# Attention in units of 512 tokens and one key head, projections between the blocks, and the table casts in new places

### What does this kernel compute?

```python
xn = rms_norm(x, ln1_g)
u_s5, q, k, v, gate_logits = split(xn @ w_in)        # 1024 -> 512, 1024, 256, 256, 2048
g_s5, g_attn = split(sigmoid(gate_logits + b_gate))
y_s5 = s5_mixer(u_s5, ...) @ w_s5_branch             # scan, GELU, GLU

# attention: 16 query heads, 4 key heads, head size 64, window 128
q = rms_norm(q, q_norm_g); k = rms_norm(k, k_norm_g) # over each head's 64
for each block of 128 queries (16 of them), keys of this block and the one before:
    s = q @ k.T / 8 + t5_bias, masked to 0 <= distance < 128
    p = exp(s - m) / (sum(exp(s - m)) + exp(sink - m))
    out = p @ v
y_attn = out @ w_attn_branch

h = x + (g_s5 * y_s5 + g_attn * y_attn) @ w_out
xn2 = rms_norm(h, ln2_g)
# PEER: top 16 of 16,384 experts for each of 8 heads; u and v tables of 16384 x 1024
out = h + sum over chosen experts of gate * gelu(xn2 . u[e]) * v[e]
```

### What does the change do?

- Attention is cut into 16 units: 512 tokens (outer loop) and one key head (inner loop), with four blocks each. All key heads' k, v, bias and mask are kept in the on-chip memory. The three projection items of the next unit are placed between the four blocks of this one; v is projected for 512 tokens and all key heads ahead of every fourth unit.
- The value operand has a 65th column of ones, so that the product of weights and values gives the row sum with it. The operands are swapped: queries are now the rows of the result. The inverse is a reciprocal of 128x4 on VectorE, and the result is transposed by TensorE and copied by ScalarE.
- Scores use one pair of banks instead of two; the weights of q, k and v are loaded in the GLU stage, ahead of its casts.
- Of the 64 table casts, 16 instead of 28 are issued in attention, four in the merge, 16 in the heads as before, and the last eight beside the first 48 steps of the expert pass, which waits for them at its 96th load.
- In the last stage the head's output matmuls use banks 2 and 3 (shared with the key scores) instead of 4 and 5 (shared with the maps), and heads 4 to 15 come every 10 steps instead of every 8.

The core of the diff:

```diff
-            eng.dma_start(out=dst[r0:r0 + 4], in_=src[r0:r0 + 4]).then_inc(cast_done, 16)
+            eng.dma_start(out=dst[r0:r0 + 4], in_=src[r0:r0 + 4]).then_inc(cast_done if i < 48 else cast_late, 16)
...
+                    for a in range(4):
+                        e.dma_start(out=w_q[:, :, a * 256:(a + 1) * 256], in_=w_in_v[:, :, 512 + a * 256:768 + a * 256]).then_inc(wqkv_in[a], 16)
+                        for dup in range(2):
+                            e.dma_start(out=w_k[:, :, a, dup * 64:(dup + 1) * 64],
+                                        in_=w_in_v[:, :, 1536 + a * 64:1600 + a * 64]).then_inc(wqkv_in[a], 16)
+                        if a == 0:
+                            e.dma_start(out=w_v, in_=w_in_v[:, :, 1792:2048]).then_inc(wv_in, 16)
...
+                    for i in range(16):
+                        e.wait_ge(p_done, 4 * i + 1)
+                        cast_tables(e, 20 + i)
...
+                    def scores(B):
+                        c, a, n = block(B)
+                        if B % 4 == 0:
+                            e.wait_ge(qk_out, outs(3 * (B // 4 + 1)))
+                        if B:
+                            e.wait_ge(sc_add, adds(B))
+                        for kb in keys(B):
+                            kb0 = (n - 1 + kb) * 128
+                            for j in range(2):
+                                ins = e.matmul(P[kb][:, j * 256:(j + 1) * 256], lhsT=kT[:, a, kb0:kb0 + 128],
+                                               rhs=qbd[B // 4 % 2][:, j, B % 4, :], start=True, stop=True)
+                        ins.then_inc(sc_mm, 1)
+
+                    for B in range(-4, NBK + 1):
+                        it = item(B)
+                        if it:
+                            m, u, i = it
+                            c, a = u // 4, u % 4
+                            if u < 4 and i == 0:
+                                e.wait_ge(wqkv_in[a], 48)
+                            bank = 2 + m % 2
+                            free(bank)
+                            lhs = w_k[:, :, a, :] if i == 2 else w_q[:, :, a * 256 + i * 128:a * 256 + (i + 1) * 128]
                             for k in range(8):
+                                ins = e.matmul(P[bank][:], lhsT=lhs[:, k, :], rhs=xnT[:, k, c * 512:(c + 1) * 512], start=k == 0, stop=k == 7)
                             ins.then_inc(qk_mm, 1)
+                            done[bank] = (qk_out, outs(m + 1) if i < 2 else outs(m + 1))
+                        elif B % 16 == 15 and B < NBK - 1:
+                            c = (B + 1) // 16
+                            if c == 0:
+                                e.wait_ge(wv_in, 16)
+                            for h in range(2):
+                                bank = 2 + h
+                                free(bank)
+                                for bb in range(2):
+                                    blk = 4 * c + 2 * h + bb
+                                    for k in range(8):
+                                        ins = e.matmul(P[bank][:, bb * 256:(bb + 1) * 256], lhsT=xnT[:, k, blk * 128:(blk + 1) * 128],
+                                                       rhs=w_v[:, k, :], start=k == 0, stop=k == 7)
+                                ins.then_inc(v_mm, 1)
+                                done[bank] = (v_out, 2 * c + h + 1)
+                        if 0 <= B + 1 < NBK:
+                            scores(B + 1)
+                        if 0 <= B < NBK:
+                            c, a, n = block(B)
+                            e.wait_ge(p_done, B + 1)
+                            if B % 16 == 0:
+                                e.wait_ge(v_out, 2 * (c + 1))
+                            if B >= 2:
+                                e.wait_ge(ob_ok, B - 1)
+                            for hh in range(4):
+                                for kb in keys(B):
+                                    ins = e.matmul(P[4 + B % 2][:, hh * 65:(hh + 1) * 65], lhsT=PTs[B % 2][:, kb, hh * 128:(hh + 1) * 128],
+                                                   rhs=v_all[:, n - 1 + kb, a, :], start=kb == keys(B)[0], stop=kb == 1)
+                            ins.then_inc(av_mm, 1)
+                        if it:
+                            e.wait_ge(qk_sq, m + 1)
+                            if m:
+                                e.wait_ge(rs_done, m)
+                            e.matmul(P[6][:], lhsT=blk1_bf[:], rhs=sq[m % 2][:], start=True, stop=True).then_inc(ms_mm, 1)
+                        if 0 <= B - 1:
+                            e.wait_ge(ob_ok, B)
+                            if B >= 2:
+                                e.wait_ge(ao_out, B - 1)
+                            for j in range(2):
+                                t0 = (B - 1) % 4 * 256 + j * 128
+                                ins = e.transpose(out=PT[:, t0:t0 + 128], in_=ob[(B - 1) % 2][:, j * 128:(j + 1) * 128], identity=id_bf[:])
+                            ins.then_inc(at_tr, 1)
...
+                    for B in range(-4, NBK + 1):
+                        it = item(B)
+                        if it:
+                            m = it[0]
+                            e.wait_ge(qk_mm, m + 1)
+                            e.activation(out=sq[m % 2][:], in_=P[2 + m % 2][:], func=AF.Square).then_inc(qk_sq, 1)
+                        elif B % 16 == 15 and B < NBK - 1:
+                            c = (B + 1) // 16
+                            for h in range(2):
+                                e.wait_ge(v_mm, 2 * c + h + 1)
+                                e.copy(out=v_all[:, 4 * c + 2 * h:4 * c + 2 * h + 2, :, 0:64],
+                                       in_=P[2 + h][:].rearrange("p (b a n) -> p b a n", b=2, a=4)).then_inc(v_out, 1)
+                        if 0 <= B + 1 < NBK:
+                            n = B + 1
+                            k0 = keys(n)[0]
+                            e.wait_ge(sc_add, adds(n + 1))
                             if n >= 2:
+                                e.wait_ge(av_mm, n - 1)
+                            e.activation(out=PTs[n % 2][:, k0:2, :], in_=tmpS[n % 2][:, k0:2, :], func=AF.Exp).then_inc(p_done, 1)
+                        if it:
+                            e.wait_ge(ms_mm, m + 1)
+                            if m >= 2:
+                                e.wait_ge(qk_out, outs(m - 1))
+                            sca.did(e.activation(out=rs[m % 2][:], in_=P[6][:], func=AF.Ln, scale=1.0 / 64, bias=epsc[:, 0:1]))
+                            sca.hold(e)
+                            e.activation(out=rs[m % 2][:], in_=rs[m % 2][:], func=AF.Exp, scale=-0.5).then_inc(rs_done, 1)
+                        if 0 <= B - 1:
+                            c, a, n = block(B - 1)
+                            e.wait_ge(at_tr, B)
+                            t0 = (B - 1) % 4 * 256
+                            e.copy(out=aoT[:, 2 * a:2 * a + 2, n * 128:(n + 1) * 128],
+                                   in_=PT[:, t0:t0 + 256].rearrange("p (j q) -> p j q", j=2)).then_inc(ao_out, 1)
...
+                    for B in range(-4, NBK):
+                        if 0 <= B + 1 < NBK:
+                            n = B + 1
+                            a = block(n)[1]
+                            if n % 4 == 0 and n < 16:
+                                e.wait_ge(bm_done, a + 1)
+                            e.wait_ge(sc_mm, n + 1)
                             if n >= 2:
+                                e.wait_ge(p_done, n - 1)
+                            for kb in keys(n):
+                                e.tensor_tensor(out=tmpS[n % 2][:, kb, :], in0=P[kb][:], in1=BM[:, a, kb * 512:(kb + 1) * 512],
+                                                op=ALU.add).then_inc(sc_add, 1)
+                        if 0 <= B:
+                            a = block(B)[1]
+                            o4 = P[4 + B % 2][:, 0:260].rearrange("p (h n) -> p h n", h=4)
+                            e.wait_ge(av_mm, B + 1)
+                            if B:
+                                e.wait_ge(ob_ok, B)
+                            e.tensor_tensor(out=dn[:], in0=o4[:, :, 64], in1=esink[:, 4 * a:4 * a + 4], op=ALU.add).then_inc(den, 1)
+                            e.wait_ge(den, 2 * B + 1)
+                            e.reciprocal(out=dn[:], in_=dn[:]).then_inc(den, 1)
+                            e.wait_ge(den, 2 * B + 2)
+                            if B >= 2:
+                                e.wait_ge(at_tr, B - 1)
+                            e.tensor_tensor(out=ob[B % 2][:].rearrange("p (h n) -> p h n", h=4), in0=o4[:, :, 0:64],
+                                            in1=dn[:].unsqueeze(2).to_broadcast([128, 4, 64]), op=ALU.mult).then_inc(ob_ok, 1)
+                        it = item(B)
+                        if it:
+                            m, u, i = it
+                            c, a = u // 4, u % 4
+                            e.wait_ge(rs_done, m + 1)
```

(30 more changed lines are left out.)

### What did one profiled run look like?

The page is one execution under the profiler, slowest core; times in us unless marked ns, Lnnn a source line. Parts: engine busy times, 40 slices in busy tenths (PEclk is TensorE's granted clock), DMA queues, the critical chain, the costliest instruction groups (busy, mean ns, idle before and its releaser), DMA issues.

```text
span 3688.1 us, 51492 instructions; the slowest of 8 cores (3658.8 to 3688.1 us)
## 1 busy us (share of the span) xinstructions
PE 2742.3 (74%) x14758; PEld 1361.4 (37%) x14992; DVE 2429.9 (66%) x6029; ACT 1147.3 (31%) x1792; POOL 480.1 (13%) x446
## 2 busy tenths in 40 slices
PE   2424955455485644437888899999989999999998
PEld 1311421222232433323433444444444444444444
DVE  6665335444511478986999899999989888533333
ACT  4411234444411333331333333333323333311111
POOL 3321020000021111120111102110121011000000
PEclk8756976788587867659999999999999999999999
DMA  4268899542415755547655677676677666776664
GB/s 107 63 94 117 109 118 113 78 57 46 80 46 128 180 146 157 140 137 240 189 169 182 198 234 243 205 216 216 206 232 225 215 209 194 242 229 192 188 193 141
DMA packets 357391, 597.26 MB, mean 162 GB/s; under 512 B 42928, under 2 KB 187568, under 8 KB 342576
## 3 DMA queue, kind: packets, MB, share of 16 engines
q1 hardware_dynamic: 313856, 424.53, 37.3%
q0 software_dynamic: 43264, 169.43, 24.2%
HBM read 570.32 MB, written 185.07 MB: 205 GB/s over the span
## 4 chain that ended last, share of the span: by engine, by line
PE 39%; DVE 16%; issue 5%; DMA 5%; ACT 2%; SPq 1%; POOL 1%; DVEq 0%; ACTq 0%; POOLq 0%
PE P L1403 18%; PE P L1393 18%; DMA s_sb<-sd 2%; PE P L1377 2%; DVE hbuf L1611 2%; DVE hbuf L1593 1%; DVE two L1574 1%; DVE trin L1561 1%; DVE E L1574 1%; DVE oh L1547 1%; DMA sd<-Uall 1%; DMA two<-sk_b 1%; DVE E L1577 1%; PE P L1344 1%; DVE two L1577 1%
## 5 line engine op out<-in xcount | busy, mean ns | idle before, releaser
L1403 PE MATMUL P<-hbuf 128*128 128x512 bf16 x3922 | 962.4, 385 | 109.0 <-DVE hbuf L1611 86.8
L1393 PE MATMUL P<-xgo,Uall 128*128 128x512 bf16 x4096 | 976.4, 382 | 17.6 <-DMA Uall<-ub 17.5
L1468 ACT ACTIVATE late<-P 128x512 bf16<-128x512 f32 x512 | 305.9, 597 | 1111.4 <-PE P L1393 1089.3
L1403 PEld LDWEIGHTS P<-hbuf 128*128 128x128 bf16 x4096 | 399.6, 99 | 610.7 <-issue 154.5
L1393 PEld LDWEIGHTS P<-xgo,Uall 128*128 128x128 bf16 x4096 | 394.3, 98 | 460.1 <-issue 30.5
L1593 DVE TENSOR_TENSOR hbuf<-late,wq 128x512 bf16<-128x512 bf16 x512 | 237.7, 464 | 293.3 <-ACT late L1468 281.1
L1456 ACT CAST stg<-P 128x512 bf16<-128x512 f32 x512 | 275.7, 592 | 482.5 <-PE P L1377 482.4
L1611 DVE TENSOR_TENSOR hbuf<-P,hbuf 128x512 f32<-128x512 f32 x476 | 327.0, 687 | 115.3 <-PE P L1403 113.6
L1281 POOL TENSOR_TENSOR oh<-oh,idxf 128x2048 bf16<-128x2048 bf16 x32 | 132.5, 4139 | 368.5 <-DVE oh L1544 328.7
L871 PE MATMUL P<-PTs,ones_bf 128*128 128x512 bf16 x116 | 52.1, 542 | 161.8 <-ACT PTs L904 161.8
L1290 POOL DMA_DIRECT2D mapd<-stg x64 | 36.1, 564 | 959.3 <-ACT stg L1456 957.9
(11 more groups left out here) (230 smaller groups left out, 3670.1 us busy)
## 6 DMA issues: line engine op xcount, KB each, us to landing
Uall<-ub SPq DMA_DIRECT2D x512, 256.0 KB, 3.5
hbuf<-vb SPq DMA_DIRECT2D x512, 256.0 KB, 4.3
mapd<-stg POOLq DMA_DIRECT2D x64, 1024.0 KB, 5.8
wq<-mapd SPq DMA_DIRECT2D x64, 1024.0 KB, 6.7
ub<-peer_u POOLq DMA_DIRECT2D x32, 1024.0 KB, 11.8
vb<-peer_v POOLq DMA_DIRECT2D x32, 1024.0 KB, 11.6
sd<-Uall SPq DMA_DIRECT2D x16, 1024.0 KB, 6.0
s_sb<-sd SPq DMA_DIRECT2D x16, 1024.0 KB, 8.7
```

The costliest lines, as they stand in the source:

```text
L1393: ins = e.matmul(P[S % 2][:], lhsT=Ub[S % NU][:, k * 128:(k + 1) * 128], rhs=xg[g % 2][:, :, k, :], start=k == 0, stop=k == 7)
L1403: ins = e.matmul(P[2 + p.n % 2][:], lhsT=Wb[:, t % 16, (p.o // 2) * 128:(p.o // 2 + 1) * 128], rhs=Vb[:, t % 16, (p.o % 2) * 512:(p.o % 2 ...
L1468: e.activation(out=Ab[S % 3], in_=P[S % 2][:], func=AF.Gelu).then_inc(gel, 1)
```

### How long did it take before?

| | before |
|---|---|
| time, median of 3 runs | 3690.84 us (3688.24 to 3977.92) |
| the profiled execution | 3689.63 us, span 3688.1 us |
| TensorE busy | 2742.3 us, 74% |
| VectorE busy | 2429.9 us, 66% |
| ScalarE busy | 1147.3 us, 31% |
| GpSimd busy | 480.1 us, 13% |
| granted TensorE clock, mean of the core | 0.872 |

### What was expected?

The prediction took attention to be bound by a chain of hand-overs, with VectorE's loop setting the new steps. It summed 3690 - 150 (attention) - 15 (banks) + 5 (casts) = 3530 us and predicted 3525 us, range 3465 to 3590.

### Faster or slower?

Faster: a run takes 2.5% less time than it did.

The changed kernel takes 3590.5 to 3598.0 us against 3686.3 to 3690.8 us: the ratio is 0.9745 with a 95% interval of [0.9716, 0.9773], so it is 2.5% faster, by some 94 us. (All times here are of executions whose two dies ran at the same clock; disturbed ones are left out.) The forecast was 3525 us with a range of 3465 to 3590 us.

The account below looks back on a forecast made before the run.

Parts of the forecast that it names:

- The stage is a chain of hand-overs: Attention: no engine busy half the time; after the change VectorE's loop sets 5.9 us steps, sixteen units taking 331 us.
- The stage goes from 533 to about 380 us: Attention: projections beside three of every four blocks and dropped wide operations give back 150 us or so.
- prologue, v and waits: Attention: prologue, v and waiting for weights and mask add about 45 us to the sixteen units' 331 us.
- the counter-case: Attention: no overlap, nothing saved; mask and bias queued behind weights and casts start it 30 us late; 3720 us, no separate chance.
- Moving the head's banks: Last stage: separating head and map banks removes part of TensorE's 55.5 us residual-sum wait, 15 us at most.
- The moved casts: Merge and first steps of the last stage: twelve casts taken from attention may cost a few us by contention, 5 us.

### Why was the prediction wrong?

The main cause of the measured gain is the shorter attention block. The stage fell from 552.4 to 366.1 us. With the projections (three for each unit of four blocks) put back ahead of the blocks, and so without the overlap, it took 406.7 us: 146 us of the 186 remain, and a block's step is 2.62 us there against 5.12 us before (64 blocks: 160 us). The row sums from a column of ones need a reciprocal of 128x4 (0.18 us) and one multiplication (0.42 us) where the kernel before had an add of 0.68 us, two activations of 0.61 and 0.63 us for which VectorE waited 1.95 us, and four multiplications that took 1.25 us together. The placement of projections between the blocks gives the other 41 us. With that add and the two activations put back into the changed kernel, a block with no projection beside it took 4.52 us instead of 2.62: the wide inverse is 1.90 of the 2.50 us. Over the whole overlapped stage it cost 73 us, 1.14 us for a block, so the two gains are not independent: beside a projection, part of the old cost is hidden.

Point by point:

- The stage is a chain of hand-overs; VectorE's loop sets a step with a projection beside the block, 5.9 us; a unit of four blocks takes 20.7 us, sixteen 331 us. The chain and the total are right: the 64 blocks ran from 531 to 863 us, 332 us in all, and in a step of 5.46 us VectorE's adds, the exponential, the projection's two activations and the scaling follow one another. The parts are less exact and partly cancel. Steps with a projection took 5.1 to 6.1 us, most steps without one 3.4 to 4.9 and not 3.0, and the 332 us hold three of the four projections of v, where a step took 10.6 to 11.2 us, while the forecast had counted v outside. The premises were a little off too: a block before took 5.12 us and not 4.8 (77 us are 15 steps and not 16), and one engine was busy over half of the stage, TensorE with 287 of 552 us.
- The stage goes from 533 to about 380 us and gives back 150 us. Here the stage's own length was mis-sized. It was 552 us, counted from its first load, and became 366 us: 186 us and not 150. The forecast counted the stage before from 475 to 1008 us, where it ran from 460.8 to 1013.2, which is 19 us more, and allowed 45 us for prologue, v and waits where 34 stood outside the blocks.
- Nothing in the sum stood for the end of the GLU stage, the one before attention; queueing of weights and casts was named only in the counter-case, as 30 us and as a late start of mask and bias. That is the main step that failed: a term put at nothing measured 42 us (35 on the mean of eight cores). With 7 MB of attention weights ahead of twelve casts the last cast landed 49.1 us after its issue instead of 8.1, the stage ended only then, and all engines stood still from about 460 to 502.7 us. With four casts moved to attention it started at 463.0 us and the kernel took 3542.6 and 3559.6 us.
- Moving the head's banks takes away part of TensorE's wait of 55.5 us for the residual sum, 15 us at most. Wrong in sign: head and route grew by 18.8 us on the slowest core and by 10.5 on the mean of eight. That wait did go, but VectorE's wait for the heads' output matmuls rose from 59.5 to 101.8 us. With the old banks alone put back the stretch took 526.3 us, no more than the 532.4 us of the change, though the expert pass behind it took 18 us more. The wider spacing that comes with the banks put the last head's matmuls and scores at 1494 to 1516 us, right ahead of the first expert matmul at 1536.7 us. With banks, spacing, four casts of the GLU stage and the eight late casts all undone the stretch took 516.5 us. Of this, banks and spacing are the likely cause, since undoing the late casts alone left it at 531.9 us; but the pass then grew by 6 us, so both together cost the last stage about 9 us (5 on the mean of cores), and spacing by itself was not measured.
- The moved casts may cost a few us by contention, 5 us in the sum. Mis-sized: the expert pass and its end grew by 24 us. Without the eight casts beside it the pass took 1999.2 us instead of 2025.1 and the end 23.0 instead of 27.1 us. In the first 400 us of the pass TensorE waited 41.4 us for loads of the u table (16.7 before), which landed in 7.5 instead of 4.1 us.

The sum with what was measured: -186 + 42 + 3 + 19 + 20 + 4 = -98 us (the two spans differ by 99 us) against the -160 us of the forecast. The gain in attention was larger than forecast and hid part of the terms that were missing. With the side changes undone (banks, spacing, and the places of the casts) the kernel took 3516.7 to 3521.2 us, near the 3525 us that had been forecast for the whole; that is chance, as attention gave 36 us more than forecast, and the 15 us that the banks were to give did not come.

### What carries over to other kernels?

A table of stage lengths before and after, each from its first load to that of the next stage, shows in one look whether a gain in one stage is paid back in others; taken on all cores, it also shows which differences are only those between cores. Here background copies were free only while their queue had run empty by the end of the stage: look at the time from issue to landing of the last one, not at the issuing engine's busy time, before more bytes are put ahead of it. In a loop that several engines pass in turn, first shorten what the loop waits for; placing other work in its gaps was worth a quarter of that here, and cost banks, memory and transfers that were moved elsewhere.

### What did the runs show of the hardware?

- A small operation in place of a wide one saved more than its own time: the two wide activations took 1.24 us, but VectorE waited 1.95 us for them. They stood behind the next block's exponential of 1.06 us on ScalarE, and the first began 0.51 us after its input was there. Where no exponential stood ahead (the last block of the changed kernel with the two activations put back) the wait was 1.55 us.
- With the casts in GpSimd's queue the DMA engines showed a busy share of 1.0 at only 113 to 120 GB/s (GLU stage of the changed kernel, 370 to 445 us), so bytes put into it were paid at that rate. In the expert pass, where the table loads go through the other queue, stretches of 100 us behind the first move 187 to 243 GB/s at shares of 0.57 to 0.76.
- Six casts of the tables in the first 160 us of the expert pass went with a landing time of the u table's loads of 7.5 us, against 4.2 us without them and 4.1 us in the kernel before, and with a DMA share of 0.94 over the first 100 us, against 0.73 in the kernel before.
- A stage ended only once the last cast that GpSimd had issued in it had landed: in the changed kernel the next stage's first load went out 1.8 us after that landing on each of the eight cores, 486 to 503 us, though their engines had been idle since 451 to 470 us.
